# VectorE's expert splits, row sums and one-hot comparisons in halves of 512 columns

**Profile.** The page is one execution under the profiler, slowest core; times in us unless marked ns, Lnnn a source line. Parts: engine busy times, 40 slices in busy tenths (PEclk is TensorE's granted clock), DMA queues, the critical chain, the costliest instruction groups (busy, mean ns, idle before and its releaser), DMA issues.

```text
span 3123.6 us, 43218 instructions
## 1 busy us (share of the span) xinstructions
PE 2873.4 (92%) x15980; PEld 2599.8 (83%) x15980; DVE 2167.6 (69%) x3699; ACT 1240.9 (40%) x2295; POOL 1316.3 (42%) x1038
## 2 busy tenths in 40 slices
PE   3996899999999999799999989889889999999997
PEld 2785687889999999798998879788888888878776
DVE  6455545887678787487777766556556888878787
ACT  3333553223367767343444434334432223323222
POOL 0002100000000000566766665565557888888883
PEclk8998899999999999899999999899989999999999
DMA  6420123225556555487877876677779999999896
GB/s 254 164 96 1 68 102 105 66 87 179 180 189 208 195 207 195 163 272 258 284 268 273 270 279 233 240 259 243 252 263 354 361 339 345 374 347 350 319 340 244
DMA packets 326206, 720.29 MB, mean 231 GB/s; under 512 B 41920, under 2 KB 157760, under 8 KB 324288
## 3 DMA queue, kind: packets, MB, share of 16 engines
q1 hardware_dynamic: 235968, 450.12, 40.9%
q0 software_dynamic: 90112, 268.76, 25.1%
HBM read 604.45 MB, written 114.29 MB: 230 GB/s over the span
## 4 chain that ended last, share of the span: by engine, by line
PE 56%; POOL 16%; issue 8%; DVE 2%; ACT 1%; DMA 1%; DVEq 0%; SPq 0%; ACTq 0%; POOLq 0%
PE mix L1353 46%; POOL rows L1786 8%; POOL picked_act L1779 8%; PE mix L111 5%; PE sps_all L1821 2%; PE sps_all L1839 1%; PE mix L1839 1%; ACT onehot L1552 1%; PE sps_all L1438 1%; DVE lo L101 1%; DMA act_in<-act_late 0%; DVE onehot L1631 0%; DMA wq_raw<-in_w_q 0%; DMA free_lo<-x_d 0%; ACT hi L96 0%
## 5 line engine op out<-in xcount | busy, mean ns | idle before, releaser
L1353 PE MATMUL mix<-a_hi,lo 128*128 128x320 f32 (+1 forms) x3072 | 835.7, 325 | 43.1 <-issue 42.4
L1779 POOL DMA_INDIRECT picked_act<-act_early,aidx x384 | 452.8, 1179 | 988.4 <-DMA act_early<-gelu 871.7
L1353 PE MATMUL mix<-a_hi,hi 128*128 128x320 f32 (+1 forms) x3072 | 835.8, 325 | 34.0 <-issue 31.1
L1353 PE MATMUL mix<-a_lo,hi 128*128 128x320 f32 (+1 forms) x3072 | 834.8, 325 | 34.9 <-issue 34.6
L101 DVE TENSOR_TENSOR lo<-raw,hi 128x1024 fp32r<-128x1024 f32 x384 | 469.5, 1223 | 539.8 <-ACT hi L96 436.2
L1786 POOL DMA_INDIRECT rows<-in_v,eidx x512 | 663.3, 1296 | 391.4 <-DVE ys L1690 221.6
L1690 DVE SCALAR_TENSOR_TENSOR ys<-rows,coef,ys 128x1024 f32<-128x1024 f32 x504 | 630.2, 1283 | 80.1 <-DMA rows<-in_v,eidx 69.0
L1353 PEld LDWEIGHTS mix<-a_hi,lo 128*128 128x128 f32 x3072 | 552.2, 193 | 54.0 <-issue 53.5
L1353 PEld LDWEIGHTS mix<-a_lo,hi 128*128 128x128 f32 x3072 | 552.2, 194 | 48.1 <-issue 47.1
L1353 PEld LDWEIGHTS mix<-a_hi,hi 128*128 128x128 f32 x3072 | 551.2, 194 | 47.6 <-issue 43.2
L96 ACT ACTIVATE hi<-raw 128x1024 fp32r<-128x1024 f32 x384 | 404.7, 1054 | 386.6 <-PE mix L1839 322.6
(11 more groups left out here) (266 smaller groups left out, 3928.4 us busy)
## 6 DMA issues: line engine op xcount, KB each, us to landing
raw<-in_u SPq DMA_DIRECT2D x256, 512.0 KB
raw<-in_v SPq DMA_DIRECT2D x128, 512.0 KB
act_late<-gelu SPq DMA_DIRECT2D x128, 320.0 KB
act_in<-act_late SPq DMA_DIRECT2D x128, 256.0 KB
act_early<-gelu SPq DMA_DIRECT2D x128, 192.0 KB
gate_d<-free_lo SPq DMA_DIRECT2D x19, 1024.0 KB
gt<-gate_d SPq DMA_DIRECT2D x64, 256.0 KB
free_lo<-gate_d SPq DMA_DIRECT2D x64, 256.0 KB
```

The source lines that it names most:

```text
L1353: done = pe.matmul(dst, w, a[:, k, cols], start=first, stop=last)
L1779: pool.indirect_dma_start(out=g.picked_act[:, e:e + 1], out_offset=None, in_=act_tables[e // (EARLY * CHOSEN)], in_offset=bass.IndirectOff ...
```

**Old kernel.**

- median of 3 runs: 3101.29 us (3095.38 to 3104.32)
- profiled execution: 3125.41 us, span 3123.6 us, mean granted clock 0.956
- busy share: TensorE, VectorE, GpSimd, ScalarE: 92%, 69%, 42%, 40%
- chain that ended last: PE 56%, POOL 16%, issue 8%, DVE 2%, ACT 1%
- sweep one / two / three, from about: 698 / 1,270 / 2,388 us

**Reference program.**

```python
def peer_ffn(h, w_q, sub_keys, u_tab, v_tab):
    ...
    vals, idx = lax.top_k(s, K)
    ...
    experts = (i1 * PEER_NKEYS + i2).reshape(T, PEER_HEADS * K)
    gates = jax.nn.softmax(top_s, axis=-1).reshape(T, PEER_HEADS * K)
    def block(args):
        xb, eb, gb = args
        a = jax.nn.gelu(jnp.einsum('td,ted->te', xb, u_tab[eb]), approximate=False)
        coeff = (gb * a.astype(jnp.float32)).astype(xb.dtype)
        return jnp.einsum('te,ted->td', coeff, v_tab[eb])
```

**Modification.** Three kinds of operation of VectorE over 1024 columns become two operations over 512 each: the lo part of an expert tile (384 times), the row sum (512 times) and the one-hot comparison (128 times; 4 of 8 tokens at a time). The semaphore that follows is raised by the second half alone. No other engine's program is changed.

```diff
+HALVES = (slice(0, HALF), slice(HALF, D))
...
 def split_expert_lo(g, dve, m):
     dve.wait_ge(g.hi_ready, m + 1)
-    split_lo(dve, g.lo[m % SPLITS][:], g.raw[m % RAWS][:], g.hi[m % SPLITS][:]).then_inc(g.lo_ready, 1)
+    for cols in HALVES:
+        last = split_lo(dve, g.lo[m % SPLITS][:, cols], g.raw[m % RAWS][:, cols], g.hi[m % SPLITS][:, cols])
+    last.then_inc(g.lo_ready, 1)
...
-        full = [P, BATCH, NKEYS]
+        half = BATCH // 2
+        full = [P, half, NKEYS]
         u = onehot_buffer(b)
         for n, rows in enumerate((g.onehot_1[u], g.onehot_2[u][:, :, NKEYS:])):
-            last = dve.tensor_tensor(rows, g.iota.unsqueeze(1).to_broadcast(full),
-                                     g.slots[:, n, first:first + BATCH].unsqueeze(2).to_broadcast(full), ALU.is_equal)
+            for at in (0, half):
+                slots = g.slots[:, n, first + at:first + at + half]
+                last = dve.tensor_tensor(rows[:, at:at + half], g.iota.unsqueeze(1).to_broadcast(full),
+                                         slots.unsqueeze(2).to_broadcast(full), ALU.is_equal)
         last.then_inc(g.compared, 1)
...
-        if e % CHOSEN < 2:
-            dve.tensor_scalar(sums, row, coef, None, ALU.mult).then_inc(g.rows_done, 1)
-        else:
+        if e % CHOSEN >= 2:
             dve.wait_ge(g.rows_done, e - 1)
-            dve.scalar_tensor_tensor(sums, row, coef, sums, ALU.mult, ALU.add).then_inc(g.rows_done, 1)
+        for cols in HALVES:
+            if e % CHOSEN < 2:
+                last = dve.tensor_scalar(sums[:, cols], row[:, cols], coef, None, ALU.mult)
+            else:
+                last = dve.scalar_tensor_tensor(sums[:, cols], row[:, cols], coef, sums[:, cols], ALU.mult, ALU.add)
+        last.then_inc(g.rows_done, 1)
```

**Predicted.** The prediction took TensorE to bound the kernel where the change acts. About 82 us more VectorE work, mostly fitting its room (4 us on the chain), stood against a few microseconds from GpSimd's shorter waits: 3104 us, between 3086 and 3122.

**Outcome.** Change in run time: +0.79%.

The changed kernel takes 3128.14 us in the median, against 3100.73 us for the kernel before on the same chips: a ratio of 1.0079 (of the means of 26 runs each) with a 95% interval of 1.0057 to 1.0102. It is slower, by about 25 us, outside the predicted range.

A forecast was written before the change was run, and what follows sets the result against it.

The forecast's parts named there:

- TensorE bounds sweep three, so at most 11 us per 400 could be won there: Sweep three: TensorE is busy 388.5 of 400 us at full clock, so other engines could win at most about 11 us.
- The second halves cost VectorE about 82 us: VectorE: 384 x 0.06 + 128 x 0.06 + 512 x 0.1, about 82 us more over 2,400 us, for which it has room.
- If GpSimd waits for the end of VectorE's operations, halves shorten its DMAs; an earlier row ends in TensorE's bound, for a few microseconds: Sweep three: GpSimd's DMAs of 0.94 to 1.93 us wait less beside halves; earlier rows mostly meet TensorE's bound, a few us.
- The way to the other side: Sweep three: earlier rows end VectorE's waits and close gaps, about 15 us, 3086 us; faster by over 0.3% had chance 0.2.
- Sweep two: TensorE's idle 33 of 500 and 51 of 450 us there were called issue gaps within a step's products, not VectorE's.

**Why the prediction was wrong.**

The forecast was 3104 us, between 3086 and 3122; the kernel takes 3128.14 us against 3100.73.

**The main cause.** In sweep three the row sums in halves let GpSimd issue its row fetches in faster bursts, TensorE stands idle, and its granted clock falls. Two runs show it, each by undoing one thing. With the row sums of sweep three put back over 1024 columns, and everything else of the change kept, the ratio to the kernel before went from 1.0079 to 0.9968. With VectorE's program left exactly as in the change and one memset of 0.33 us per row put on GpSimd, it went to 0.9970. Each removes about 1.1%, or 34 us.

**What links the two, by the trace.** The signal by which TensorE says that a product is done (the semaphore `tile_done`) reaches ScalarE late: 26 of 125 hi parts of sweep three start more than 0.5 us late right after it, by up to 8 us, and none did before the change. The lo parts and the next product are late with them. The `v` tiles themselves land as fast as before (5.0 us in the median, 5.3 before). Why the signal is late isn't shown. A hint is that of the 26 late signals 17 came 0.7 to 2.3 us after GpSimd's last issue before a pause, though its waits for buffers take only 17% of the sweep, and the other nine within 0.21 us of the end of one of its issues.

**What it looks like in sweep three**, by one profile each ("fetch" is GpSimd's median time for a row's DMA between 2,500 and 3,000 us; "distance" the median from one row's issue to the next between 2,420 and 3,000; "late" the number of hi parts that start more than 0.5 us late right after TensorE's signal; "remote" ScalarE's waits called so, each of them ended by that signal; idle and low clock are TensorE's; a memset is a fill of 128 x 256 on GpSimd):

| kernel | fetch us | distance us | late | remote us | idle us | low clock us | sweep three us |
|---|---|---|---|---|---|---|---|
| before | 1.43 | 3.49 | 0 | 0 | 15 | 3 | 718 |
| halves in the first two sweeps alone | 1.44 | 3.44 | 0 | 0 | 15 | 14 | 721 |
| 1008 and 16 columns | 1.56 | 3.37 | 0 | 0 | 24 | 10 | 729 |
| the change, one memset per row | 0.96 | 3.17 | 1 | 0 | 10 | 14 | 712 |
| the change, sums whole in sweep three | 1.00 | 3.00 | 14 | 39 | 15 | 10 | 718 |
| lo parts and comparisons alone in halves | 1.03 | 3.00 | 14 | 41 | 18 | 17 | 723 |
| the change, at most 4 rows in flight | 1.02 | 2.84 | 20 | 97 | 40 | 31 | 755 |
| halves in sweep three alone | 1.02 | 2.85 | 22 | 93 | 40 | 34 | 756 |
| row sums alone in halves | 1.02 | 2.85 | 25 | 123 | 44 | 41 | 758 |
| the change | 1.02 | 2.85 | 26 | 135 | 43 | 34 | 764 |
| the change, two memsets per row | 1.18 | 3.32 | 0 | 0 | 44 | 38 | 766 |

Down to a distance of 3.0 us sweep three keeps its length; at 2.85 it takes some 40 us more. The two runs with 14 late signals lost nothing in sweep three, so some lateness is absorbed. The last row lost for another reason: there VectorE waited 106 us for rows. The change's sweep three is 46 us longer than before; 27.5 us of that is added idle time. The other 18.5 us is busy time for the same matmuls (721.0 against 702.5 us): 31 us more pass at the lower level of the clock (1.2 and not 2.4 GHz), which by an estimate at half speed makes some 15 of it.

**Point by point.**

- *TensorE bounds sweep three, so at most 11 us per 400 could be won there.* True, and read the wrong way round. A stage that TensorE fills to 97% has nothing to win and everything to lose. I bounded the gain by its idle time and put no price on making it idle. This is the step that failed, together with the third point below: the idle time of sweep three measured 43 us where it had been 15.
- *The second halves cost VectorE about 82 us.* Measured: 384 x 0.07 + 128 x 0.07 + 512 x 0.125, or about 100 us; the row sum's share was taken at 0.1 us and is 0.125. The conclusion was right: with two operations of 1008 and 16 columns, which cost VectorE the same, the ratio is 0.9995 (0.9967 to 1.0023), and with the change whole and one memset per row on GpSimd it is 0.9970. VectorE did have room.
- *If GpSimd waits for the end of VectorE's operations, halves shorten its DMAs; an earlier row ends in TensorE's bound, for a few microseconds.* The first half holds: the median row DMA fell from 1.43 to 1.02 us, and VectorE's waits for rows from 69 us to none in the list. The second half failed. A freed GpSimd was given no way to harm TensorE, and sweep three took 46 us more: TensorE's signals reached ScalarE late, and TensorE waited 34 us for lo parts where it had waited 13. Nor did rows come earlier on the whole: GpSimd now waits 132 us for row buffers that VectorE has still to free, where it had waited 7.
- *The way to the other side* was sought in a faster kernel only. The gain named there, no more waiting of VectorE for rows, came about in full and was worth nothing.
- *Sweep two.* I took its gaps as none of VectorE's affair. Its length moves with the change: by one profile each 1145 us before, 1113 with the change, 1068 with the row sums alone in halves, 1163 with the lo parts and comparisons alone, with the same TensorE program. The profile before lies 25 us above its kernel's median, so the ratios are the better witness. With halves in the first two sweeps alone the kernel is faster, 0.9973 (0.9949 to 0.9996), and halving the row sums there, beside lo parts and comparisons in halves, takes the ratio from 1.0091 to 0.9968. So part of the loss of sweep three is given back.

**Left open.** Why TensorE's signals come late isn't known. They are no invention of the change: in sweep two of the kernel before, 24 waits of ScalarE called remote, 277 us in all, each end with a rise of `tile_done`, up to 28 us after the product's last matmul. A limit of four rows in flight didn't help (1.0094), so it isn't the number of rows in flight. The dearer row sum alone isn't enough, since the run with one memset per row had it too and lost nothing; whether the fast issues alone are enough, with whole row sums, was not tried, and a memset breaks up GpSimd's run of issues as well as slowing it. How far the row fetches and the tiles' loads hinder each other on the DMA engines, which are 95% busy before and 91% after, was not tried either. Lo parts and comparisons alone in halves cost 0.9% (1.0091), and sweep three, at 723 us, holds little of it; why TensorE pauses between matmuls in sweep two, with no wait that the profile names, is not explained.

**What to carry to other kernels.**

An engine that is slow for an accidental reason may be what keeps the others in order. Before you free it, ask what it will issue earlier; when a loss comes with it, put the old pace back by itself, as 0.33 us per row did here, and see whether the loss goes. Where one engine fills 97% of a stage, price what could make it idle and not only what it could win, and add the clock that it loses with it. A wait that the profile calls remote looks like a late transfer: look up which semaphore ended it, and when the transfer landed. When the total hardly moves, compare the stages: row sums alone in halves measured 1.0008, with 40 us lost in sweep three by its profile and a gain before it.

**What the runs showed of the hardware.**

An indirect DMA of GpSimd takes 0.94 us when VectorE does nothing, and more beside VectorE's fp32 operations with two inputs in SBUF: a row's DMA between 2,500 and 3,000 us took 1.43 us in the median (mean 1.42) with operations of 1024 columns, 1.56 (1.40) with 1008 and 16, and 1.02 (1.09) with 512 and 512. So the length of the operation counts, not VectorE's busy time, which was 612 to 614 us in both of the last. With the lo parts in halves and the row sums whole the median is 1.03 but the mean 1.30. The Trainium skill says, on its page "SBUF — State Buffer" under "Who interferes with whom", that a VectorE instruction with two SBUF inputs contends with a GpSimd instruction that reads SBUF, and infers that `tensor_tensor` all the same does not stall descriptor generation. The traces agree with the first; against the second, in sweep three before the change 108 indirect DMAs with nothing but TENSOR_TENSOR beside their first 0.9 us took 1.44 us in the median, and 25 with VectorE idle 0.94, so the measurement decides.

The fixed cost of one more operation is 0.07 us for a subtraction and 0.125 us for the row sum, which takes its factor from a column of SBUF. The Trainium skill gives about 75 ns per instruction for built-in operations in a row ("Vector Engine (DVE) Microarchitecture Reference", "Measured stream behaviour on trn2"); the subtraction is near that, the row sum above it.

TensorE's signal that a product is done can come long after the product's last matmul in the trace. When it was in time ScalarE started 0.10 us after that matmul; late ones came up to 8 us after it in sweep three of the changed kernel, and up to 28 us in sweep two of the kernel before.
